# Second recurrence of a two-block layer kernel: off-diagonal blocks copied by GpSimd instead of transferred, and another order of SyncE's transfers

## The edit

Six transfers for each pair (sp_levels) are taken out; GpSimd copies the same blocks (pool_levels) behind each solve, with a drain after every copy. The semaphore "levels" now counts both levels, and its waits are changed to match. In wv_sp the solved block's way out and back stand first, and the next pair's blocks out and in behind them.

```diff
--- before.py
+++ after.py
@@ -1748,7 +1748,7 @@
         SCRATCH = ws(T_SOLVE + 1)[:, P:2 * P].rearrange("p (c i) -> p c i", i=BASE16)
         wv = lambda n: s("wv_" + n)
         for name in ("in0", "in1", "chunk", "sums", "exps", "factors", "tok", "tok_sb",
-                     "nt", "nt_sb", "bt", "masked", "r1", "bv", "n_out", "n_in", "levels", "levels6", "solved", "y_zero", "late0", "late1",
+                     "nt", "nt_sb", "bt", "masked", "r1", "bv", "n_out", "n_in", "levels", "solved", "y_zero", "late0", "late1",
                      "y_out", "y_in", "w", "w_sb", "yup", "inverse", "pq", "pq_sb", "products", "oa", "oa_sb", "fgr",
                      "hop", "st", "o", "osq", "ovar", "ors", "done"):
             wv(name)
@@ -1829,16 +1829,6 @@
             for g in range(2):
                 sp.dma_start(SOLVE_IN[q % 2][rows(g)], by_block(n_d[q % 2])).then_inc(wv("n_in"), 16)
 
-        def sp_levels(sp, q):
-
-            wait(sp, wv("w"), 2 * q)
-            for l, w in ((5, 16), (6, 32)):
-                for b in range(P // (2 * w)):
-                    at, to = b * 2 * w, (b * 2 * w) % CH + w
-                    view = lambda i: ws(i)[at:at + w, :].rearrange("p (z i) -> p z i", i=CH)[:, :, to:to + w]
-                    sp.dma_start(view(T_N5 if l == 5 else T_N6), view(N_OF(q))
-                                 ).then_inc(wv("levels" if l == 5 else "levels6"), 16)
-
         def sp_solved_out(sp, v):
             sp.wait_ge(wv("solved"), v + 1)
             for g in range(2):
@@ -1857,11 +1847,10 @@
                 f(p)
 
         def wv_sp(sp, t):
+            at(t + 2, lambda q: sp_solved_out(sp, q), 1)
+            at(t + 2, lambda q: sp_solved_back(sp, q), 1)
             at(t + 3, lambda q: sp_blocks_out(sp, q), 1)
-            at(t + 2, lambda q: sp_solved_out(sp, q), 1)
             at(t + 3, lambda q: sp_blocks_in(sp, q), 1)
-            at(t + 2, lambda q: sp_solved_back(sp, q), 1)
-            at(t + 2, lambda q: sp_levels(sp, q), 1)
 
         def pool_solve(pool, v):
 
@@ -1879,8 +1868,22 @@
                 m = P_TT(SOLVED[:, 0:c, j + 1:], SOLVED[:, 0:c, j + 1:], SCRATCH[:, 0:c, 0:w], ALU.subtract)
             m.then_inc(wv("solved"), 1)
 
+        def pool_levels(pool, q):
+
+            pool.wait_ge(wv("nt_sb"), q + 1)
+            wait(pool, wv("w"), 2 * q)
+            nc.gpsimd.drain()
+            for l, w in ((5, 16), (6, 32)):
+                for b in range(P // (2 * w)):
+                    at, to = b * 2 * w, (b * 2 * w) % CH + w
+                    view = lambda i: ws(i)[at:at + w, :].rearrange("p (z i) -> p z i", i=CH)[:, :, to:to + w]
+                    nc.gpsimd.tensor_copy(view(T_N5 if l == 5 else T_N6), view(N_OF(q)))
+                    m = nc.gpsimd.drain()
+                m.then_inc(wv("levels"), 1)
+
         def wv_pool(pool, t):
             at(t, lambda q: pool_solve(pool, q))
+            at(t, lambda q: pool_levels(pool, q))
 
 
         def token_bank(q, i):
@@ -1946,9 +1949,9 @@
         def pe_level_w(pe, v, l):
             pe.wait_ge(wv("inverse"), 3 * v + l + 1)
             if l:
-                pe.wait_ge(wv("levels6"), 32 * (v + 1))
+                pe.wait_ge(wv("levels"), 2 * v + 2)
             else:
-                pe.wait_ge(wv("levels"), 64 * (v + 1))
+                pe.wait_ge(wv("levels"), 2 * v + 1)
                 wait(pe, wv("ors"), v - 1)
             for m in range(TB):
                 for h in range(2):
@@ -2100,8 +2103,7 @@
         def act_nt(act, q):
             act.wait_ge(wv("nt"), q + 1)
             if q > 1:
-                act.wait_ge(wv("levels"), 64 * (q - 1))
-                act.wait_ge(wv("levels6"), 32 * (q - 1))
+                act.wait_ge(wv("levels"), 2 * (q - 1))
             A(by_head(ws(N_OF(q))), quarter(2, CH), ACT.Copy).then_inc(wv("nt_sb"), 1)
 
         def act_token(act, q, i):
@@ -2419,7 +2421,6 @@
                 for r in range(2):
                     sp.dma_start(by_row(y_d[v], r), YT(0)[rows(r)].rearrange("p (z i) -> p z i", i=CH)
                                  ).then_inc(s("prep_in"), 16)
-            sp_levels(sp, 0)
             sp.wait_ge(s("prep_in"), RATES_IN + 48 * PAIRS + 64)
             sp_solved_out(sp, 0)
             sp_solved_back(sp, 0)
@@ -2500,6 +2501,7 @@
                     nc.gpsimd.memset(ws(T_N5, 2), 0.0)
                     nc.gpsimd.drain().then_inc(wv("y_zero"), 1)
                     pool_solve(pool, 0)
+                    pool_levels(pool, 0)
                 if n in RATE_PAIRS:
                     rate_store(pool, n)
                 elif n in KEY_PAIRS:
```

## The computation

```python
def wkv7_scan(r, w, k, v, kk, a):
    def step(state, inp):
        r_t, w_t, k_t, v_t, kk_t, a_t = inp
        sa = jnp.einsum('bhvk,bhk->bhv', state, -kk_t)
        state = (state * w_t[:, :, None, :]
                 + sa[..., None] * (kk_t * a_t)[:, :, None, :]
                 + v_t[..., None] * k_t[:, :, None, :])
        return state, jnp.einsum('bhvk,bhk->bhv', state, r_t)
    ...
    _, out = lax.scan(step, state0, xs)
```

## Where the time went without the edit

| | us |
|---|---|
| median of 3 runs | 3448.85 |
| lowest, highest | 3445.24, 3454.91 |
| the profiled execution's own time | 3452.13 |
| its span | 3450.4 |

### Its profile

How to read it: one execution, slowest core, us unless ns; L and a number is a source line. 1 busy time by engine, 2 the same in 40 slices (tenths; PEclk the granted TensorE clock), 3 DMA queues, 4 the chain that set the end, 5 groups by cost and what they waited for, 6 DMA issues and landing times.

```text
span 3450.4 us, 51304 instructions
## 1 busy us (share of the span) xinstructions
PE 3308.2 (96%) x20966; PEld 2682.0 (78%) x20966; DVE 1844.9 (53%) x2416; ACT 1356.9 (39%) x1587; POOL 423.9 (12%) x804
## 2 busy tenths in 40 slices
PE   6999999999999999999999999999999997889897
PEld 1678888888887888888888867888888886777785
DVE  7666666666667233444423456242456435667545
ACT  2343544443444133444422236242445533444323
POOL 0001223132221000000000000000010113434000
PEclk9999999999999999999999999999999998999898
DMA  9422232233322432222222314444464555554321
GB/s 387 164 79 93 88 106 94 88 114 105 109 100 89 165 134 86 85 81 86 80 88 104 123 55 159 146 138 140 161 233 161 213 176 142 124 135 105 134 98 73
DMA packets 200156, 435.18 MB, mean 126 GB/s; under 512 B 114608, under 2 KB 118064, under 8 KB 166192
## 3 DMA queue, kind: packets, MB, share of 16 engines
q1 hardware_dynamic: 153536, 311.00, 26.6%
q0 software_dynamic: 21872, 77.67, 6.6%
q10 hardware_dynamic: 24576, 44.05, 4.0%
HBM read 370.80 MB, written 60.29 MB: 125 GB/s over the span
## 4 chain that ended last, share of the span: by engine, by line
PE 88%; DVE 5%; ACT 2%; issue 1%; DMA 1%; SPq 1%; ACTq 1%; POOLq 1%; DVEq 0%; POOL 0%
PE PJ L321 18%; PE PJ L323 18%; PE PJ L322 18%; PE AB L321 6%; PE AB L323 6%; PE AB L322 6%; PE AB L1956 1%; PE AB L1965 1%; PE PJ L1977 1%; PE AB L2027 1%; DMA WK<-ada 1%; PE PJ L1892 1%; PE AB L256 1%; PE AB L495 1%; PE AB L547 1%
## 5 line engine op out<-in xcount | busy, mean ns | idle before, releaser
L321 PE MATMUL PJ<-XH,WH 128*128 128x512 f32 x2816 | 1112.2, 395 | 15.0 <-DVE XL L469 7.6
L323 PE MATMUL PJ<-XH,WL 128*128 128x512 f32 x2816 | 1098.9, 390 | 0.0
L322 PE MATMUL PJ<-XL,WH 128*128 128x512 f32 x2816 | 1098.7, 390 | 0.0
L354 DVE TENSOR_TENSOR WL<-RAW,WH 128x2048 fp32r<-128x2048 f32 (+1 forms) x234 | 539.2, 2304 | 639.4 <-ACT WH L350 635.4
L350 ACT ACTIVATE WH<-RAW 128x2048 fp32r<-128x2048 f32 (+1 forms) x236 | 449.4, 1904 | 783.7 <-PE PJ L323 547.6
L321 PEld LDWEIGHTS PJ<-XH,WH 128*128 128x128 f32 x2816 | 530.1, 188 | 125.5 <-issue 17.5
L323 PEld LDWEIGHTS PJ<-XH,WL 128*128 128x128 f32 x2816 | 529.8, 188 | 111.8
L322 PEld LDWEIGHTS PJ<-XL,WH 128*128 128x128 f32 x2816 | 530.3, 188 | 108.7 <-issue 2.2
L321 PE MATMUL AB<-XH,WH 128*128 128x512 f32 (+1 forms) x960 | 380.0, 396 | 11.6 <-DVE XL L469 7.6
L323 PE MATMUL AB<-XH,WL 128*128 128x512 f32 (+1 forms) x960 | 375.3, 391 | 0.0
L322 PE MATMUL AB<-XL,WH 128*128 128x512 f32 (+1 forms) x960 | 375.2, 391 | 0.0
(11 more groups left out here) (537 smaller groups left out, 3932.7 us busy)
## 6 DMA issues: line engine op xcount, KB each, us to landing
RAW<-w SPq DMA_DIRECT2D x232, 1024.0 KB, 4.8
WK<-ada SPq DMA_DIRECT2D x32, 1024.0 KB, 6.7
GATE<-gate POOLq DMA_DIRECT2D x64, 256.0 KB, 2.9
rkvg_scratch<-WK POOLq DMA_DIRECT2D x16, 1024.0 KB, 5.0
factors_scratch<-WK POOLq DMA_DIRECT2D x48, 256.0 KB, 2.9
X<-factors_scratch ACTq DMA_DIRECT2D x35, 256.0 KB, 4.0
x_scratch<-X POOLq DMA_DIRECT2D x8, 1024.0 KB, 5.7
rates_scratch<-WK POOLq DMA_DIRECT2D x16, 512.0 KB, 4.6
```

The costliest lines, as they stand in the source:

```text
L321: nc.tensor.matmul(bank[0:width, n, :], hi, xh, start=first, stop=False)
L322: nc.tensor.matmul(bank[0:width, n, :], hi, xl, start=False, stop=False)
L323: m = nc.tensor.matmul(bank[0:width, n, :], lo, xh, start=False, stop=last)
L354: nc.vector.tensor_tensor(WL[k % 2][:, :, 0:w], narrow(RAW[k % 2], w), WH[k % 2][:, :, 0:w].bitcast(F32), ALU.subtract).then_inc(wl_ready, 1)
```

## On the chip

The edit cost 2.2% of the run time.

| | before | after |
|---|---|---|
| median, us | 3451.88 (4 runs) | 3527.89 (4 runs) |
| lowest, highest | 3445.24, 3462.69 | 3522.92, 3532.95 |
| span of the profiled execution | 3450.4 | 3521.2 |

The change makes the kernel slower: the ratio after to before is 1.0217, with a 95% interval from 1.0185 to 1.0249, and the medians are 76 us apart. Whether it is more than 2% slower the interval leaves open.

A forecast was written before the change was run, and what follows sets the result against it. The prediction took a serial loop of GpSimd's solve and SyncE's awaited transfers to bound the second recurrence: 3448.85 + 106 for the longer period - 3 for removed waits = 3552 us, range 3520 to 3580.

The forecast's parts named there:

- The step that gave the direction: Second recurrence, SyncE's queue: the new order makes solved block out, back, next blocks out, in and solve one serial chain.
- the matmuls have slack in the longer period: Second recurrence, TensorE: with solves 29.6 us apart, the matmuls are not what sets the pace.
- What stood between two solves before: Old order, second recurrence: both round trips overlap; only the next blocks' load and landing separate solves, 8.07 us.
- The mis-sized term: Second recurrence, solve to solve: 29.6 us instead of 22.0, so 14 intervals of 7.6 us more cost 106 us.
- the 16.9 us of transfers: Serial chain between two solves, read once in the old kernel from 2852.62 to 2866.02 plus 3.52.
- as the solve has fewer neighbours to share with: GpSimd's solve in the new order: reason for taking a period of 29.6 us rather than 29.9, with 13.04 of solve.
- What the change removes is little: Six transfers for each pair in the second recurrence: they held TensorE once, for 7.4 us.
- the prediction's 3 us: Gain from taking most of TensorE's first wait away and starting the last pair's matmuls straight behind its solve.
- The copies' place: GpSimd, second recurrence: copies run in the 16.9 us with nothing to solve, adding nothing to the period.

## Afterwards

### Why the prediction was right, and where it was too high

**The step that gave the direction was right.** The main cause of the 76 us is the order of SyncE's four transfers for each pair. Before, the next pair's blocks left for DRAM before the solved block did, and came in directly behind it. In the new order the queue first awaits the solved block's landing, sends it back, and only then sends the next blocks out, awaits them and brings them in. Since the next solve needs those blocks, all of it became one serial loop, and the solves start 27.47 us apart instead of 22.15: 14 intervals of 5.3 us are 74.5 us. The order alone, with nothing else changed, measured 3537.57 us, 1.0218 of the kernel before; the copies alone, with the old order, measured 3442.31 us, 0.9953. The Trainium skill says in "DMA: Bandwidth & Descriptors", section "Anatomy of one DMA — SWDGE (gpsimd) path", that the DMA engines don't wait on semaphores and that a wait is made on the issuing sequencer before dispatch. The trace agrees for SyncE's queue: in the round from 3104 it issued nothing between 3105.96 and 3109.69, the solved block landed at 3109.68, and the blocks left 0.05 us after the way back had been issued (3110.96 to 3111.01), though their data had been ready.

**That the matmuls have slack in the longer period was right.** Leaving 5 of the 15 columns out of the solve took 53 us from the changed kernel (ratio 1.0043 in place of 1.0217) and nothing from the kernel before (ratio 1.0006). So TensorE and what feeds it set the pace before, and the solve with its transfers does after. In the changed kernel TensorE's granted clock is lower in the recurrence, 0.85 against 0.95 from 3000 to 3100, while it idles between pairs. This is not what costs: with the shorter solve the clock from 3000 to 3100 was still 0.90, and the time went with the solve.

**What stood between two solves before was read too favourably.** The prediction said that both round trips overlapped and that only the load of the next blocks and its landing stood there. In the mean the next blocks left just 0.7 us before the solve ended, so their way out stood in the gap as well; in the round that the prediction read, 4 of the 8.07 us passed before the load was issued. The queue held them until TensorE's and ScalarE's work had made them (113.2 us in 14 rounds). The sum didn't suffer, as it took the measured period of 22.0 us for before.

**The mis-sized term is the period.** The prediction took 29.6 us from solve to solve and so 7.6 us more for each pair, 106 us. Measured were 27.47 and 5.3, 75 us. It took the 16.9 us of transfers from the one place in the trace of before where they ran one after the other, at the start of the recurrence. In the running loop they take 13.8 (the means leave out the round at that place):

| issue to next issue, us | the place in the kernel before | mean in the loop after |
|---|---|---|
| solved block out, to its way back | 5.75 | 4.50 |
| way back, to blocks in | 7.02 | 5.39 |
| blocks in, to the solve | 4.15 | 3.89 |

The changed kernel itself is slow at that place: its first such chain, from 2851.82 to 2869.99, takes 18.2 us, of which 9.5 us pass from blocks out to blocks in. There other traffic filled the transfer engines: in the kernel before a share of 0.66 and 182 GB/s from 2840 to 2866, against 0.40 and 102 GB/s in the loop after from 3000 to 3100. The Trainium skill says in "DMA: Bandwidth & Descriptors", section "Latency and other measured facts", that a lighter load on HBM makes the fixed cost of a transfer smaller. The two stretches go that way; no run here changed the load alone. The solve was off the other way: 13.7 us measured, where the prediction had let it fall below 13.04 "as the solve has fewer neighbours to share with". By the timelines VectorE is busy during 82% of the solve's time after, and during 64% before, so the solve had more of a neighbour and not less. With the order alone it was 45%, and the solve took 12.51 us. The solve's length goes with VectorE's share in these three kernels; no run changed that share alone.

**"What the change removes is little" was a miss under the old order, and is open under the new one.** The prediction gave the six transfers 7.4 us, the one wait that the trace put down to them. With the order put back and the copies kept, the kernel took 3442.31 us, 0.9953 of before, some 16 us. In the kernel before, TensorE idled 16.0 us in 9 places ahead of the level matmuls for which the trace named no releaser. With copies these are gone, and they stay gone when six transfers of the same shape are issued that nobody awaits (3434.81 us, 0.9946). So the win most likely comes from matmuls that no longer wait for a landing, with the higher granted clock that goes along with less idle time. Under the new order, where the prediction's 3 us stood, the win can't be read: 1.0217 with copies and 1.0218 with transfers, with intervals that would hide 0.5%.

**The copies' place was right.** They take 3.4 us in a round in which GpSimd then idles for over 9 us more, 1.52 and 7.93 us in the round shown.

**Of the loss, the awaited landing is the larger part.** With GpSimd's copies in place the new order costs 86 to 91 us (3442.31 to 3527.89 us). Moving only the solved block's way back behind the next blocks gives back 50 to 54 of them (3478.07 us, ratio 1.0059 in place of 1.0217). The other 36 us were not taken apart further; in that kernel the blocks leave 1.5 us behind the solve's end, and with the old order 2.0 us ahead of it.

### What to carry to other kernels

When a queue issues in order, a transfer whose wait is long must not stand ahead of one that is ready and that starts the next round: write down the loop from one round's slow stage to the next one's, and add up each awaited landing in it, before changing the order. A stage that is off the path can be put on it by order alone; here 13.0 us of solve and its transfers had hidden behind 22 us of matmuls and what feeds them. A landing time is taken from a stretch with the traffic that the new loop will have; and idle time that the trace puts down to "issue" just ahead of a consumer of transferred data should be compared with the landing of that transfer.

### What the runs showed of the hardware that was not expected

Six small transfers for each pair, 1024 pieces of 64 or 128 bytes, take SyncE 3.9 to 5.2 us to issue in the kernel before. Yet adding them where nobody awaits them changed nothing measurable (0.9946 with, 0.9953 without, intervals that overlap). On GpSimd the same blocks take 3.4 us in the round from 3104, six copies with a drain behind each: 1.80 us for four of 16x128 and 1.44 us for two of 32x256.

Transfers of a pair that overlap take longer each, and overlapping them still wins: with the way back moved behind the next blocks, the two steps from blocks out to the next solve took 9.4 us instead of 7.9, and the kernel was 50 us faster.
